# New places for the mixer steps of block 2 and for some steps of the opening

**Profile.** The page is one execution under the profiler, slowest core; times in us unless marked ns, Lnnn a source line. Parts: engine busy times, 40 slices in busy tenths (PEclk is TensorE's granted clock), DMA queues, the critical chain, the costliest instruction groups (busy, mean ns, idle before and its releaser), DMA issues.

```text
span 2223.9 us, 28960 instructions
## 1 busy us (share of the span) xinstructions
PE 2159.3 (97%) x11206; PEld 2049.3 (92%) x11206; DVE 1481.0 (67%) x2300; ACT 1043.4 (47%) x1406; POOL 357.7 (16%) x359
## 2 busy tenths in 40 slices
PE   8998999999999999999999999999999999999997
PEld 4556899999999999999999999999999999999996
DVE  8688555768567658876666576576668885665444
ACT  5354442556445454554443655444555454432232
POOL 6234100000112103431010001101103401100001
PEclk9998999999999999999999999999999999999998
DMA  8896333343345355563353334335346733343331
GB/s 256 246 290 178 129 105 122 106 121 122 105 150 188 121 142 172 180 177 114 114 177 114 114 107 137 113 118 180 114 141 159 183 124 106 114 146 125 121 120 63
DMA packets 200551, 317.66 MB, mean 143 GB/s; under 512 B 97184, under 2 KB 131616, under 8 KB 200160
## 3 DMA queue, kind: packets, MB, share of 16 engines
q1 hardware_dynamic: 200288, 315.58, 46.5%
q0 software_dynamic: 128, 0.23, 0.0%
HBM read 287.07 MB, written 29.08 MB: 142 GB/s over the span
## 4 chain that ended last, share of the span: by engine, by line
PE 87%; DVE 8%; ACT 2%; POOL 1%; issue 1%; DMA 0%; SPq 0%; POOLq 0%; DVEq 0%; ACTq 0%
PE acc L1073 26%; PE acc L1075 26%; PE acc L1074 26%; PE acc L1169 5%; PE acc L1181 1%; DVE w_hl L1280 1%; DVE rstd L1406 1%; DVE act_hl L1280 1%; POOL tmp L753 1%; PE acc L1203 1%; DVE x_acc L1280 1%; PE acc L1194 1%; PE acc L1193 1%; ACT act_hl L1046 0%; DVE c1t L1280 0%
## 5 line engine op out<-in xcount | busy, mean ns | idle before, releaser
L1073 PE MATMUL acc<-act_hl,w_hl 128*128 128x416 f32 x2448 | 867.0, 354 | 12.5 <-DVE act_hl L1280 8.5
L1075 PE MATMUL acc<-act_hl,w_hl 128*128 128x416 f32 x2448 | 854.5, 349 | 0.0
L1074 PE MATMUL acc<-act_hl,w_hl 128*128 128x416 f32 x2448 | 854.4, 349 | 0.0
L1280 DVE TENSOR_TENSOR w_hl<-w_raw,w_hl 128x1024 fp32r<-128x1024 f32 x416 | 514.5, 1253 | 52.4 <-ACT w_hl L850 51.6
L1073 PEld LDWEIGHTS acc<-act_hl,w_hl 128*128 128x128 f32 x2448 | 461.0, 188 | 24.2 <-DVE act_hl L1280 12.7
L1074 PEld LDWEIGHTS acc<-act_hl,w_hl 128*128 128x128 f32 x2448 | 461.8, 189 | 2.1 <-issue 1.8
L1075 PEld LDWEIGHTS acc<-act_hl,w_hl 128*128 128x128 f32 x2448 | 460.8, 188 | 1.2
L850 ACT ACTIVATE w_hl<-w_raw 128x1024 fp32r<-128x1024 f32 x416 | 430.2, 1051 | 66.4 <-DMA w_raw<-in_w_ffn 64.5
L1280 DVE TENSOR_TENSOR x_acc<-x_acc,acc 128x416 f32<-128x416 f32 x480 | 267.3, 583 | 184.0 <-PE acc L1075 179.6
L753 POOL TENSOR_TENSOR tmp<-tmp 128x416 f32<-128x416 f32 x117 | 151.2, 1293 | 1383.1 <-ACT tmp L861 1154.4
L1073 PE MATMUL acc<-ff_hl,w_hl 128*128 128x416 f32 x880 | 313.6, 356 | 10.9 <-issue 7.6
(11 more groups left out here) (194 smaller groups left out, 1788.8 us busy)
## 6 DMA issues: line engine op xcount, KB each, us to landing
w_raw<-in_w_ffn SPq DMA_DIRECT2D x330, 512.0 KB, 3.7
w_raw<-in_w_in SPq DMA_DIRECT2D x60, 512.0 KB, 3.5
w_raw<-in_w_out SPq DMA_DIRECT2D x40, 512.0 KB, 3.2
s5y<-y_dram SPq DMA_DIRECT2D x48, 256.0 KB, 4.3
x_acc<-in_x SPq DMA_DIRECT2D x4, 1664.0 KB, 7.3
out_y<-x_acc SPq DMA_DIRECT2D x8, 832.0 KB, 6.7
s5v<-v_dram SPq DMA_DIRECT2D x48, 128.0 KB, 4.2
w_raw<-in_w_glu SPq DMA_DIRECT2D x10, 512.0 KB, 3.6
```

The lines of the kernel that those rows point to most:

```text
L1073: pe.matmul(out, w(0), x(0), start=first, stop=False)
L1074: pe.matmul(out, w(0), x(1), start=False, stop=False)
L1075: return pe.matmul(out, w(1), x(0), start=False, stop=last)
L1280: return v.tensor_tensor(out, x, y, op)
```

**Starting point.**

| | before |
|---|---|
| median of 3 runs (lowest, highest) | 2226.02 us (2222.0, 2229.61) |
| profiled execution: time, span | 2225.65 us, 2223.9 us |
| mean granted TensorE clock | 0.99 |
| PE busy | 2159.3 us (97%) |
| PEld busy | 2049.3 us (92%) |
| DVE busy | 1481.0 us (67%) |
| ACT busy | 1043.4 us (47%) |
| POOL busy | 357.7 us (16%) |
| chain that ended last | PE 87%, DVE 8%, ACT 2%, POOL 1%, issue 1% |

**Reference program.**

```python
h = _rmsnorm(x, p['norm_mix'])
z = jnp.einsum('btd,de->bte', h, p['w_in'])          # xl | gl | us, 512 each
xc, new_conv = _causal_conv(xl, conv_buf, p['conv_w'], p['conv_b'])
hl, new_lru = _rglru(xc, lru_h, ...)                 # a = exp(-8 r softplus(-lambda)), linear scan
y_lru = hl * jax.nn.gelu(gl)
ys, new_re, new_im = _s5(us, ssm_re, ssm_im, ...)    # complex diagonal recurrence, 32 groups of 64 states
g = jax.nn.gelu(ys)
y_ssm = g * jax.nn.sigmoid(jnp.einsum('bte,ef->btf', g, p['ssm_w_glu']) + p['ssm_b_glu'])
mix = jnp.concatenate([_rmsnorm(y_lru, ...), _rmsnorm(y_ssm, ...)], axis=-1)
x = x + jnp.einsum('bte,ed->btd', mix, p['w_out'])
h2 = _rmsnorm(x, p['norm_ffn'])
ff = jax.nn.silu(jnp.einsum('btd,df->btf', h2, p['w_gate'])) * jnp.einsum('btd,df->btf', h2, p['w_up'])
x = x + jnp.einsum('btf,fd->btd', ff, p['w_down'])
```

**Modification.** In `TURNING` (block 2's mixer) 46 steps get other places, most of them one to three places away; the order within a place changes too. In `EARLY_US` the load `xr` of block 3's input goes from place 0 to 4, and the four input products and most steps around them are gathered in places 12 and 13. In `FIRST` the loads `fv 0`, `ft 0`, `ft 1` and `fv 1` move ahead of `tt 3`, the decay constants `pl` ahead of `xe 1`, and the convolution `cv 1` ahead of `ge 2`. Three waits are added that the new orders need. What is computed stays the same.

```diff
 TURNING:
-(28, ('xl', 1)), (28, ('cv', 1)), (28, ('zl', 0)), (28, ('zl', 1)), (28, ('gl', 1)), (29, ('ga', 0)), (29, ('ga', 1)),
-(30, ('bx', 0)), (30, ('bx', 1)), (30, ('la', 0)), (30, ('lb', 0)), (30, ('s5', 0)), (31, ('lc', 0)), (31, ('xl', 2)),
-(31, ('s5', 1)), (32, ('s5', 2)), (33, ('ld', 0)), (33, ('gl', 2)), (33, ('cv', 2)), (33, ('s5', 3)), (34, ('gl', 3)),
+(26, ('xl', 0)), (26, ('cv', 0)), (26, ('xl', 1)), (27, ('zst', 2)), (28, ('ga', 0)), (29, ('zl', 0)), (29, ('cv', 1)),
+(29, ('gl', 1)), (29, ('ga', 1)), (29, ('zst', 3)), (29, ('s5', 0)), (29, ('bx', 0)), (30, ('la', 0)), (30, ('bx', 1)),
+(31, ('lb', 0)), (31, ('gl', 2)), (31, ('zl', 1)), (32, ('s5', 1)), (32, ('s5', 2)), (32, ('ld', 0)), (33, ('lc', 0)),
+(33, ('s5', 3)), (33, ('xl', 2)), (33, ('gl', 3)), (33, ('xl', 3)), (33, ('cv', 2)), (34, ('s5', 4)), (34, ('ld', 1)),
...
-(40, ('s5', 8)), (41, ('nls', 0)), (41, ('ld', 2)), (41, ('s5', 9)), (42, ('ld', 3)), (42, ('s5', 10)), (42, ('gst', 1)),
-(43, ('gs', 0)), (43, ('nls', 1)), (44, ('zl', 3)), (44, ('s5', 11)), (46, ('s5', 12)),
+(40, ('ld', 2)), (40, ('s5', 8)), (41, ('gst', 1)), (41, ('gld', 0)), (41, ('s5', 9)), (43, ('ld', 3)), (43, ('gs', 0)),
+(43, ('gld', 1)), (44, ('s5', 10)), (44, ('zl', 3)), (44, ('nls', 0)), (45, ('gs', 1)), (45, ('nls', 1)), (45, ('s5', 11)),
+(46, ('s5', 12)),
...
-EARLY_US = [(0, ('xr', 0)), (9, ('sq1', 0)), (9, ('e1', 0)), (9, ('sq1', 1)), (10, ('e1', 1)), (10, ('sq1', 2)), (10, ('e1', 2)), (10, ('sq1', 3)), (11, ('e1', 3)), (11, ('s1h', 0)), (12, ('n1', 0)), (12, ('us', 0)), (13, ('ue', 0)), (13, ('zst', 0)), (13, ('us', 1)), (14, ('ue', 1)), (14, ('zst', 1)), (14, ('us', 2)), (15, ('ue', 2)), (15, ('zst', 2)), (16, ('us', 3)), (17, ('ue', 3)), (17, ('zst', 3))]
+EARLY_US = [(4, ('xr', 0)), (7, ('e1', 0)), (7, ('sq1', 0)), (9, ('sq1', 1)), (9, ('e1', 1)), (9, ('sq1', 2)), (10, ('sq1', 3)), (11, ('e1', 2)), (11, ('s1h', 0)), (12, ('zst', 0)), (12, ('e1', 3)), (12, ('n1', 0)), (12, ('ue', 0)), (12, ('us', 0)), (12, ('us', 1)), (12, ('us', 2)), (12, ('ue', 1)), (12, ('us', 3)), (13, ('ue', 2)), (13, ('ue', 3)), (15, ('zst', 1)), (17, ('zst', 2)), (20, ('zst', 3))]
 FIRST:
-('vs', 1), ('tr', 3), ('bt', 3), ('tt', 3), ('vs', 2), ('ge', 1), ('ue', 2, 1), ('ue', 3, 1), ('vs', 3), ('xe', 1), ('pl', 0),
-('gg', 1), ('fv', 0), ('ft', 0), ('xl', 1), ('zst', 1, 1), ('zst', 2, 1), ('ft', 1), ('fv', 1), ('zl', 1), ('ft', 2),
-('ge', 2), ('gl', 2), ('fy', 0), ('ga', 0), ('gg', 2), ('cv', 1), ('mv', 0),
+('vs', 1), ('tr', 3), ('bt', 3), ('fv', 0), ('ft', 0), ('ft', 1), ('fv', 1), ('tt', 3), ('vs', 2), ('ge', 1), ('ue', 2, 1),
+('ue', 3, 1), ('vs', 3), ('pl', 0), ('xe', 1), ('gg', 1), ('xl', 1), ('zst', 1, 1), ('zst', 2, 1), ('zl', 1), ('ft', 2),
+('cv', 1), ('ge', 2), ('gl', 2), ('fy', 0), ('ga', 0), ('gg', 2), ('mv', 0),
@@ ScalarE @@
                 elif kind == "e1":
+                    act.wait_ge(next_in, 32)
                     for k in H_PARTS[j]:
@@ VectorE @@
                     gain = G_MIX if kind == "h1" else G_FFN
+                    if (kind, b, j) == ("h1", AHEAD, 0):
+                        v.wait_ge(x_in[AHEAD % 2], 16 * ((AHEAD + 1) // 2))
                     v.wait_ge(rstd_done, n + 1)
...
                         v.wait_ge(h_hi, split_at(kind, b) + k + 1)
+                        v.wait_ge(sq_done, SQ_AT[("n1", b)] + k + 1)
                         stt(act_hl[0][:, k, 1, 0:tk], ahead[:, k, 1, 0:tk], v1(G_MIX + k), act_hl[0][:, k, 0, 0:tk].bitcast(F32), MUL, SUB)\
```

More of the change, by code:

```diff
@@ L86 @@
 MIXER = [(15, ('sq1', 0)), (16, ('sq1', 1)), (18, ('sq1', 2)), (19, ('sq1', 3)), (20, ('s1h', 0)), (21, ('n1', 0)), (21, ('h1', 0)), (23, ('h1', 1)), (23, ('h1', 2)), (23, ('h1', 3)), (25, ('gl', 0)), (25, ('us', 0)), (25, ('us', 1)), (25, ('us', 2)), (25, ('us', 3)), (25, ('zst', 0)), (25, ('zst', 1)), (25, ('zst', 2)), (25, ('zst', 3)), (26, ('xl', 0)), (27, ('cv', 0)), (28, ('xl', 1)), (28, ('cv', 1)), (28, ('zl', 0)), (28, ('zl', 1)), (28, ('zl', 2)), (28, ('zl', 3)), (28, ('gl', 1)), (29, ('ga', 0)), (29, ('ga', 1)), (30, ('bx', 0)), (30, ('bx', 1)), (30, ('la', 0)), (30, ('lb', 0)), (31, ('lc', 0)), (31, ('xl', 2)), (31, ('s5', 0)), (33, ('ld', 0)), (33, ('gl', 2)), (33, ('cv', 2)), (33, ('s5', 1)), (34, ('s5', 2)), (34, ('gl', 3)), (34, ('s5', 3)), (35, ('xl', 3)), (35, ('ld', 1)), (35, ('cv', 3)), (36, ('s5', 4)), (36, ('ga', 2)), (36, ('bx', 2)), (37, ('ga', 3)), (37, ('bx', 3)), (37, ('s5', 5)), (37, ('s5', 6)), (37, ('la', 1)), (37, ('gst', 0)), (38, ('lb', 1)), (38, ('lc', 1)), (38, ('s5', 7)), (39, ('gld', 0)), (41, ('nls', 0)), (41, ('ld', 2)), (41, ('s5', 8)), (42, ('ld', 3)), (42, ('s5', 9)), (43, ('s5', 10)), (43, ('gst', 1)), (43, ('gs', 0)), (43, ('nls', 1)), (44, ('s5', 11)), (44, ('s5', 12)), (45, ('s5', 13)), (46, ('s5', 14)), (47, ('gst', 2)), (47, ('s5', 15)), (47, ('gld', 1)), (48, ('s5', 16)), (49, ('gs', 1)), (49, ('s5', 17)), (49, ('gst', 3)), (50, ('slh', 0)), (50, ('gld', 2)), (50, ('gld', 3)), (51, ('nl', 0)), (51, ('ml', 0)), (51, ('gs', 2)), (52, ('ml', 1)), (53, ('gs', 3)), (54, ('glu', 0)), (54, ('glu', 1)), (55, ('ns', 0)), (57, ('ms', 0)), (57, ('ms', 1)), (58, ('out', 0)), (58, ('out', 1)), (58, ('out', 2)), (58, ('out', 3)), (58, ('out', 4)), (58, ('out', 5)), (58, ('out', 6)), (58, ('out', 7)), (58, ('sq2', 0)), (58, ('s2h', 0)), (59, ('n2', 0)), (61, ('h2', 0)), (63, ('h2', 1)), (64, ('h2', 2)), (65, ('h2', 3))]
-TURNING = [(15, ('sq1', 0)), (16, ('sq1', 1)), (18, ('sq1', 2)), (19, ('sq1', 3)), (20, ('s1h', 0)), (21, ('n1', 0)), (21, ('h1', 0)), (23, ('h1', 1)), (23, ('h1', 2)), (23, ('h1', 3)), (25, ('gl', 0)), (25, ('us', 0)), (25, ('us', 1)), (25, ('us', 2)), (25, ('us', 3)), (25, ('zst', 0)), (25, ('zst', 1)), (26, ('zst', 2)), (26, ('zst', 3)), (26, ('xl', 0)), (27, ('cv', 0)), (28, ('xl', 1)), (28, ('cv', 1)), (28, ('zl', 0)), (28, ('zl', 1)), (28, ('gl', 1)), (29, ('ga', 0)), (29, ('ga', 1)), (30, ('bx', 0)), (30, ('bx', 1)), (30, ('la', 0)), (30, ('lb', 0)), (30, ('s5', 0)), (31, ('lc', 0)), (31, ('xl', 2)), (31, ('s5', 1)), (32, ('s5', 2)), (33, ('ld', 0)), (33, ('gl', 2)), (33, ('cv', 2)), (33, ('s5', 3)), (34, ('gl', 3)), (34, ('s5', 4)), (35, ('xl', 3)), (35, ('ld', 1)), (35, ('cv', 3)), (35, ('s5', 5)), (36, ('ga', 2)), (36, ('bx', 2)), (36, ('gst', 0)), (37, ('ga', 3)), (37, ('bx', 3)), (37, ('s5', 6)), (37, ('la', 1)), (38, ('zl', 2)), (38, ('lb', 1)), (38, ('lc', 1)), (38, ('s5', 7)), (39, ('gld', 0)), (40, ('s5', 8)), (41, ('nls', 0)), (41, ('ld', 2)), (41, ('s5', 9)), (42, ('ld', 3)), (42, ('s5', 10)), (42, ('gst', 1)), (43, ('gs', 0)), (43, ('nls', 1)), (44, ('zl', 3)), (44, ('s5', 11)), (46, ('s5', 12)), (47, ('s5', 13)), (47, ('gld', 1)), (48, ('s5', 14)), (48, ('gst', 2)), (49, ('s5', 15)), (49, ('gs', 1)), (50, ('s5', 16)), (50, ('slh', 0)), (50, ('gld', 2)), (51, ('s5', 17)), (51, ('nl', 0)), (51, ('ml', 0)), (51, ('gs', 2)), (52, ('gst', 3)), (52, ('ml', 1)), (53, ('gld', 3)), (54, ('gs', 3)), (54, ('glu', 0)), (54, ('glu', 1)), (55, ('ns', 0)), (57, ('ms', 0)), (57, ('ms', 1)), (58, ('out', 0)), (58, ('out', 1)), (58, ('out', 2)), (58, ('out', 3)), (58, ('out', 4)), (58, ('out', 5)), (58, ('out', 6)), (58, ('out', 7)), (58, ('sq2', 0)), (58, ('s2h', 0)), (59, ('n2', 0)), (61, ('h2', 0)), (63, ('h2', 1)), (64, ('h2', 2)), (65, ('h2', 3))]
@@ new lines @@
```

(3 more changed lines are left out.)

**Outcome.** The kernel now needs 0.58% less time.

The changed kernel takes 2213.58 us (median of 4 runs, 2211.61 to 2214.9) against 2226.81 us (median of 4, 2222.0 to 2229.61) for the kernel before beside it: 13.2 us less, a ratio of 0.9942 with a 95% interval of 0.9923 to 0.9961.

What follows compares the result with a forecast made beforehand. TensorE sets the pace in block 2's mixer, so only its gaps can be won: 4.7 + 4 + 2 - 2.5 = 8.2 us off 2226.0, that is 2218 us, range 2208 to 2228.

Steps and rivals of the forecast that it cites:

- block 3's early steps: Steps preparing block 3's inputs, now packed together: a source of new waits, within the 2.5 us allowed.
- The first gap: Block 2's mixer: 3.01 us of TensorE idle after VectorE's 7.38 us wait; to go with clock loss, about 4.7 us.
- The second gap: Block 2's mixer: 4.57 us of TensorE idle, laid to blocked VectorE; over half to go, about 4 us of 6.3.
- The third gap: Block 2's mixer: 1.38 us of TensorE idle, said to come in the same way; left standing.
- The opening: Second convolution ready sooner, gate product's 2.15 us wait gone, VectorE-bound shift carried to the end: about 2 us.
- New waits: Block 2's state-space loads closer to their first product, and block 3's preparing steps packed: 2.5 us allowed as loss.

Runs made afterwards that it cites:

- those five alone: Kernel before with lb 0, ld 2, ld 3, s5 10 and s5 11 moved in block 2's mixer: 2214.86 us against 2225.15, ratio 0.9957.

**Why the prediction was right in sign and range, and wrong in its parts.**

The kernel became faster by 13.2 us; 8.2 had been forecast, 2218 us with a range down to 2208. The main cause: in block 2's mixer TensorE lost 10.3 us to gaps and some 3 us more to a lowered clock behind them, since VectorE handed over residuals (the low parts of weights and activations that the next product needs) late, and moving five entries of the list takes most of that away. With those five alone the kernel took 2214.86 us against 2225.15, and the mixer's stretch fell by 11.2 us, as far as with the whole list (10.3). The rest, 2.9 us, came from block 3's early steps. That the total fell into the range owes something to luck: misses of about 7 us one way and 2 us the other partly cancelled, and the range was 20 us wide.

- **The first gap** was forecast to go with its clock loss, 4.7 us, because VectorE stood 7.38 us for ScalarE's exponentials ahead of a weight residual. Right. With that one step moved a place later the gap of 3.01 us went and the clock stayed full there. The stretch shrank by 3.6 us only: in that run a later wait of TensorE grew from 1.00 to 1.58 us, and the low clock behind the second gap, still open, took 2.9 us in place of 2.2.
- **The second gap** was forecast to go by over half, 4 of 6.3 us, with the same reason: a waiting step holds the residuals back. Two moves were named for it, the squares of the recurrent output later and the state-space steps spread. The size was too small and the reason wrong. VectorE had no pause from 908.3 us to the end of the residual at 923.9 us; two scans and two state-space steps were packed into two places. With these spread and the squares left where they were, the gap went whole and the stretch lost 6.9 us. The step that failed was taking one cause for both gaps without reading VectorE's idle column in front of the second. Its price was also read too low: the clock took 2.2 us over the 6 us behind it, not 1.7.
- **The third gap**, 1.38 us, was left standing, and a wait of 1.00 us behind it was not counted. They shrank to 0.5 and 0.4 us in the changed kernel and stood at 1.4 us each with the five entries alone, so some of the other entries did it; which was not tried.
- **Block 3's early steps** had been counted as a risk alone. They gave 2.9 us alone: TensorE had waited 2.07 us for the sums of block 3's squares, and the clock behind it was at 0.83 over 10 us. Both stood in the trace before the change, and the forecast's sum did not look at that stretch.
- **The opening** was forecast to give 2 us: the 2.15 us wait of a gate product would go, and VectorE-bound work behind it would carry the shift on. The wait went and nothing followed; later gate products waited 3.4 us in place of the 1.5 us that had been left, and the first stretch took 592.9 us against 592.2. The step that failed is "bound by VectorE". ScalarE set the pace: a Gelu between two groups of sigmoids cost two table loads of 1.28 us. With this Gelu moved behind the decay's root in the changed kernel, VectorE's state-space steps came 2.9 us earlier.
- **New waits** were allowed for with 2.5 us, by late state-space loads. Their sum was about right, 0.95 + 1.12 us, but both are waits for weight residuals; the loads showed 0.3 us in one run and nothing in the changed kernel.

So 8.2 and 13.2 differ by +2.9 (block 3's steps, not counted), +2.9 (second gap, 6.9 for 4), about +1.5 (third gap and the wait behind it) and -2 (opening), 5.3 us in all for the 5.0 measured; the first gap and the new waits were near their sums.

**What to carry to other kernels.**

Where a tuned kernel is bound by one engine, list that engine's gaps over the whole stretch that a change touches, and read for each what the engine that released it did just before: idle time in front of a late row means a wait to move back, a run of rows without any means work to spread, and the two need different moves. Then count the clock behind each gap as part of its price. Before a saved wait is carried to the end of a stage, look whether another engine of the chain, here ScalarE with its table loads, comes no earlier.

**What the runs showed of the hardware.**

- A gap of TensorE cost more than its length. Behind the gaps of 3.01 and 4.57 us, and behind the pair of 2.07 and 0.94 us, the granted clock fell to the lower of its two levels, 1.2 in place of 2.4 GHz, for part of the next microseconds (0.83, 0.66 and 0.83 over 10 us); in the changed kernel, where TensorE's longest wait in these stretches was 1.12 us, it stayed at 1.00. The price varied for the same gap: behind the second one a stretch of 10 us was granted 0.83 in one run and 0.71 in another.
- ScalarE's table loads took 1.28 us each, and two of them with a Gelu of 0.55 us held the chain of the opening: with that Gelu moved, VectorE's steps behind came 2.9 us earlier. The Trainium skill, "ScalarE: Activation LUTs", section "What ACT_TABLE_LOAD costs", gives about 1283 ns for a load; the trace agrees, with 1.28 us. The same section of the Trainium skill adds a drain of about 1380 ns to every switch; that does not show here, where the Gelu started at 113.13 us and the sigmoids before the load had ended at 111.82 us.
- Some of VectorE's operations took longer beside GpSimd's. In its work without a pause ahead of the 4.57 us gap, the copy of 128x4 elements took 1.06 us, where the same copy took 0.17 us at 912.4 us, and the residual `ff_hl` 1.47 us in place of 0.59; in both cases a GpSimd product of 1.24 and 2.11 us was running and ended as they did or half a microsecond earlier. The Trainium skill, "SBUF — State Buffer", section "Who interferes with whom", says that VectorE's copies can contend with GpSimd for a shared pair of ports, that its operations with two inputs in SBUF do so with GpSimd's reads, and that the order of issue decides which of the two waits; the rows fit it, but no run here took GpSimd's operation away.
